# The blocked triangular inverse of a gated delta rule, with half the columns per level and a transposed copy in place of a second product

**Trace summary.** The page is one execution under the profiler, slowest core; times in us unless marked ns, Lnnn a source line. Parts: engine busy times, 40 slices in busy tenths (PEclk is TensorE's granted clock), DMA queues, the critical chain, the costliest instruction groups (busy, mean ns, idle before and its releaser), DMA issues. The chain is left out here.

```text
span 2753.6 us, 37277 instructions
## 1 busy us (share of the span) xinstructions
PE 2534.8 (92%) x14028; PEld 1843.3 (67%) x14028; DVE 1457.9 (53%) x2690; ACT 692.0 (25%) x1306; POOL 793.1 (29%) x655
## 2 busy tenths in 40 slices
PE   8999996999798889588869997899999999999999
PEld 5555554899644444255548775687888888888887
DVE  4565644566256655133434533357877877871132
ACT  2434421232245556333321102212100000000000
POOL 0101101355133444343407312034323323311530
PEclk9999998899899999799989998999999999999999
DMA  6011013211521002777734303232111111122345
GB/s 221 26 50 51 26 50 122 77 45 55 158 75 56 23 21 66 239 266 253 246 138 157 127 16 122 92 115 68 46 46 33 45 46 38 40 84 101 145 152 91
DMA packets 205092, 263.59 MB, mean 96 GB/s; under 512 B 58673, under 2 KB 134962, under 8 KB 204530
## 3 DMA queue, kind: packets, MB, share of 16 engines
q1 hardware_dynamic: 181730, 188.33, 21.6%
q0 software_dynamic: 16928, 60.96, 6.2%
q10 hardware_dynamic: 6256, 11.93, 1.4%
HBM read 227.55 MB, written 37.81 MB: 96 GB/s over the span
## 5 line engine op out<-in xcount | busy, mean ns | idle before, releaser
L3495 PE MATMUL tr_bank<-ahead_turned,ahead_main 128*128 128x272 f32 x1056 | 249.3, 392 | 1.4 <-issue 1.4
L3556 PE MATMUL tr_bank<-tr_early,ahead_turned 128*128 128x272 f32 x1056 | 242.3, 392 | 0.0
L3495 PEld LDWEIGHTS tr_bank<-ahead_turned,ahead_main 128*128 128x128 f32 x1056 | 200.6, 190 | 43.0 <-issue 1.8
L3556 PEld LDWEIGHTS tr_bank<-tr_early,ahead_turned 128*128 128x128 f32 x1056 | 200.6, 190 | 41.4
L1105 PE MATMUL front_wide<-front_w_nat,front_x 128*128 128x512 f32 (+1 forms) x576 | 224.2, 546 | 0.0
L1105 PEld LDWEIGHTS front_wide<-front_w_nat,front_x 128*128 128x128 f32 x576 | 109.4, 190 | 107.5 <-issue 95.7
L3246 POOL TENSOR_TENSOR tr_early<-tr_early,tr_small 128x1088 f32<-128x1088 f32 x22 | 54.7, 2488 | 382.0 <-DVEq L4015 382.0
L1874 POOL TENSOR_SCALAR pa_s_win<-pa_s_win,pa_sums 128x640 f32<-128x640 f32 (+4 forms) x64 | 104.5, 1648 | 175.9 <-DVEq L1991 175.9
L1091 PE MATMUL front_acc<-front_x,front_w_c 128*128 128x364 f32 (+1 forms) x480 | 150.1, 472 | 0.0
L1091 PEld LDWEIGHTS front_acc<-front_x,front_w_c 128*128 128x128 f32 x480 | 92.3, 192 | 56.8 <-issue 3.1
L2516 PE MATMUL ns_cc<-ahead_turned,ns_wab 64*64 64x256 f32 x2048 | 120.3, 394 | 3.3 <-issue 3.0
(11 more groups left out here) (599 smaller groups left out, 5043.5 us busy)
## 6 DMA issues: line engine op xcount, KB each, us to landing
ahead_main<-in_cache_kv SPq DMA_DIRECT2D x136, 256.0 KB, 4.2
ahead_turned<-in_w_down SPq DMA_DIRECT2D x40, 704.0 KB, 4.3
ahead_main<-in_w_up SPq DMA_DIRECT2D x44, 512.0 KB, 4.7
ahead_main<-in_cache_kv POOLq DMA_DIRECT2D x80, 256.0 KB, 4.7
ns_last<-in_cache_kv POOLq DMA_DIRECT2D x40, 256.0 KB, 4.8
ahead_main<-in_cache_memT POOLq DMA_DIRECT2D x2, 4096.0 KB
tr_early<-in_cache_memV POOLq DMA_DIRECT2D x2, 4096.0 KB
front_w_c<-in_w_chan SPq DMA_DIRECT2D x12, 512.0 KB, 3.5
```

Source lines behind the costliest of these rows:

```text
L3495: mm = pe.matmul(out[:, h, :], w[:, k, :], b[:, k, cols], start=(k == 0), stop=(k == KD // 2 - 1))
L3556: mm = pe.matmul(out[:, h, :], w[:, f_, :], b[:, f_, cols], start=(f_ == 0), stop=(f_ == FH - 1))
```

**Old kernel.**

| | us |
|---|---|
| median of 3 runs | 2749.58 |
| the profiled execution | 2755.34 |
| its span in the trace | 2753.6 |
| PE busy over the span | 2534.8 (92%) |
| PE busy from 500 to 555 us | 54.43 of 55 |
| PE busy from 608 to 655 us | 47.00 of 47 |
| DVE busy from 608 to 655 us | 31.06 of 47 |
| POOL busy from 608 to 655 us | 23.73 of 47 |
| ACT busy from 608 to 655 us | 15.66 of 47 |

**Reference program.**

```
# A = I + L, L strictly lower triangular, from decays and key products
# T = inverse(A);  u = T @ (beta * v);  w = T @ (beta * exp(g) * k)
# step: v_new = u - w @ S;  o = q_dec @ S + qk @ v_new
#       S = S * exp(g_last) + k_dec.T @ v_new
```

**Change tried.** At each level only the right-hand block of every pair of blocks changes in Z. The change forms Y and the update of Z for those columns alone (64 of 128 per head), packs them side by side, and subtracts them from those columns of Z. The product that updated X is gone: at the start of the next level, behind Y, TensorE transposes all of Z into the Z bank, and VectorE copies the changed (left) blocks of it into X. That copy is now waited for by this level's product for Z, and no longer by its Y. At level 6 a 64 x 64 transpose feeds X in the same way. In VectorE's order the copy stands at the head of the next level, behind the other work of the level before, where the subtraction from X stood at once behind that from Z.

```diff
-        Y = several("Y", 2)
+        Y = several("Y", 2, (P, H, P // 2))
...
+        def blocks_at(ap, l, odd):
+            return ap.rearrange("p (j e n) -> p j e n", e=2, n=1 << l)[:, :, odd, :]
+
+        def joined(ap, l):
+            return ap.rearrange("p (j n) -> p j n", n=1 << l)
+
+        def near(b):
+            return b[:, 0:2 * P]
+
+        def hf(h):
+            return slice(h * P // 2, (h + 1) * P // 2)
+
+        LEFT, RIGHT = 0, 1
...
                 def y_product(t, l):
                     s = slot(t)
                     pe.wait_ge(z_ready[s], z_at(t, l - 1))
+                    if l == 6:
+                        for h in range(H):
+                            mm = pe.matmul(a_bank[s][LO, h * P + 64:(h + 1) * P], bm_of(t)[HI, h, LO], Z[s][HI, h, HI], start=True, stop=True)
+                        mm.then_inc(y_done[s], 1)
+                        for h in range(H):
+                            mm = pe.transpose(z_bank[s][LO, h * P:h * P + 64], Z[s][LO, h, LO], ident[LO, LO])
+                        mm.then_inc(x_done[s], 1)
+                        return
+                    pe.wait_ge(tm_ready[s], z_at(t, l))
+                    for h in range(H):
+                        mm = pe.matmul(near(a_bank[s])[:, hf(h)], tm[s][:, h, :], blocks_at(Z[s][:, h, :], l, RIGHT), start=True, stop=True)
+                    mm.then_inc(y_done[s], 1)
+                    if l > 1:
+                        for h in range(H):
+                            mm = pe.transpose(z_bank[s][:, hd(h)], Z[s][:, h, :], ident[:, :])
+                        mm.then_inc(x_done[s], 1)
+
+                def zx_products(t, l):
+                    s = slot(t)
+                    pe.wait_ge(y_ready[s], e_at(t, l))
                     if l == 1:
                         pe.wait_ge(x0_ready[s], nth(t) + 1)
                     else:
                         pe.wait_ge(x_ready[s], x_at(t, l - 1))
...
-                    per_head(z_bank[s], lambda h: X[s][:, h, :], lambda h: Y[s][:, h, :]).then_inc(z_done[s], 1)
-                    if l == 5:
-                        for h in range(H):
-                            mm = pe.matmul(a_bank[s][LO, h * P:h * P + 64], Y[s][LO, h, LO], X[s][LO, h, LO], start=True, stop=True)
-                        mm.then_inc(x_done[s], 1)
-                    elif l < last_level(t):
-                        per_head(a_bank[s], lambda h: Y[s][:, h, :], lambda h: X[s][:, h, :]).then_inc(x_done[s], 1)
+                    for h in range(H):
+                        mm = pe.matmul(near(z_bank[s])[:, hf(h)], X[s][:, h, :], Y[s][:, h, :], start=True, stop=True)
+                    mm.then_inc(z_done[s], 1)
...
-                        act.activation(flat(Y[s]), a_bank[s][:, :], ACT.Copy).then_inc(y_ready[s], 1)
+                        act.activation(flat(Y[s]), near(a_bank[s]), ACT.Copy).then_inc(y_ready[s], 1)
...
-                        dve.tensor_tensor(flat(Z[s]), flat(Z[s]), z_bank[s][:, :], ALU.subtract).then_inc(z_ready[s], 1)
+                        z = blocks_at(flat(Z[s]), l, RIGHT)
+                        dve.tensor_tensor(z, z, joined(near(z_bank[s]), l), ALU.subtract).then_inc(z_ready[s], 1)
...
                     if l == 5:
-                        dve.tensor_tensor(X[s][LO, :, LO], X[s][LO, :, LO], heads_of(a_bank[s], LO)[:, :, LO], ALU.subtract).then_inc(x_ready[s], 1)
+                        dve.tensor_copy(X[s][LO, :, 0:32], heads_of(z_bank[s], LO)[:, :, 0:32]).then_inc(x_ready[s], 1)
                     else:
-                        dve.tensor_tensor(flat(X[s]), flat(X[s]), a_bank[s][:, :], ALU.subtract).then_inc(x_ready[s], 1)
+                        dve.tensor_copy(blocks_at(flat(X[s]), l, LEFT), blocks_at(z_bank[s][:, :], l, LEFT)).then_inc(x_ready[s], 1)
...
+                        if l > 1:
+                            take_x(a, l - 1)
+                            take_x(b, l - 1)
                         take_z(a, l)
-                        take_x(a, l)
                         take_z(b, l)
-                        take_x(b, l)
...
+                    take_x(a, 5)
+                    take_x(b, 5)
                     scores_out(a)
```

More of the change, by code:

```diff
@@ L345, in y_product @@
                         pe.wait_ge(x_ready[s], x_at(t, l - 1))
-                    if l == 6:
-                        for h in range(H):
[L348 to L356, removed]
                     if l == 1 and nth(t):
@@ L360, in zx_products @@
                         for h in range(H):
-                            mm = pe.matmul(z_bank[s][LO, h * P + 64:(h + 1) * P], X[s][LO, h, LO], Y[s][LO, h, HI], start=True, stop=True)
+                            mm = pe.matmul(z_bank[s][LO, h * P + 64:(h + 1) * P], X[s][LO, h, LO], Y[s][LO, h, :], start=True, stop=True)
                         mm.then_inc(z_done[s], 1)
                         return
-                    per_head(z_bank[s], lambda h: X[s][:, h, :], lambda h: Y[s][:, h, :]).then_inc(z_done[s], 1)
-                    if l == 5:
-                        for h in range(H):
-                            mm = pe.matmul(a_bank[s][LO, h * P:h * P + 64], Y[s][LO, h, LO], X[s][LO, h, LO], start=True, stop=True)
-                        mm.then_inc(x_done[s], 1)
-                    elif l < last_level(t):
-                        per_head(a_bank[s], lambda h: Y[s][:, h, :], lambda h: X[s][:, h, :]).then_inc(x_done[s], 1)
+                    for h in range(H):
+                        mm = pe.matmul(near(z_bank[s])[:, hf(h)], X[s][:, h, :], Y[s][:, h, :], start=True, stop=True)
+                    mm.then_inc(z_done[s], 1)
                 def solve(t):
@@ L561, in take_y @@
                     if l == 6:
-                        act.activation(Y[s][LO, :, HI], heads_of(a_bank[s], LO)[:, :, HI], ACT.Copy).then_inc(y_ready[s], 1)
+                        act.activation(Y[s][LO, :, :], heads_of(a_bank[s], LO)[:, :, HI], ACT.Copy).then_inc(y_ready[s], 1)
                     else:
-                        act.activation(flat(Y[s]), a_bank[s][:, :], ACT.Copy).then_inc(y_ready[s], 1)
+                        act.activation(flat(Y[s]), near(a_bank[s]), ACT.Copy).then_inc(y_ready[s], 1)
                 def fill_corner(t):
```

**Outcome.** Run time went up by 0.72%.

The changed kernel took 2772.59 us (median of 6 executions, 2768.95 to 2778.91), the kernel before 2753.39 us beside it. The ratio is 1.0072, 95% interval 1.0058 to 1.0086: slower by 0.7%. The profiled execution has a span of 2768.0 us, 14.4 more than before. The whole difference arises in the delta stage: before the change its first matmul started at 461.42 us and the next stage's first transpose at 719.82; after it they start at 462.11 and 737.75. The stage is 17.2 us longer, and some 3 us come back later.

The account below looks back on a forecast made before the run. TensorE was taken to bound the delta stage: about 17 us saved by transposes, 0 for halved columns, less 11 us of waits for the copy into X, net 6 us, giving 2742 us, 0.3% faster; range 2732 to 2752 us.

Parts of the forecast that it names:

- The sign: Whole kernel: forecast faster, 2742 us, 0.3%; chances faster by over 0.5% 0.18, within 0.5% 0.77, slower by over 0.5% 0.05.
- The second product becomes a transpose: Delta stage, TensorE: one pass per head, four transposes 0.44 us, 0.45 less than a product; about 17 us saved in all.
- Halving the columns saves nearly nothing: Delta stage, products for Y and Z: the weights set a pass's time, 109 to 111 ns; saving counted as 0.
- TensorE will idle: Delta stage, waits for VectorE's copy into X: some 2.7 us in each first three pairs, 3 more in the first.
- 17 less 11 is 6 us: Delta stage net: 17 us of TensorE time saved less 11 us of waits, 6 us, giving 2742 us, 0.3% faster.
- The way to a slower kernel: First three pairs: copy waits of 4 to 5 us at several levels, 25 us, stage start delayed; about 2758 us.

**Why the prediction was wrong.**

**Outcome.** Forecast was 2742 us (2732 to 2752), 0.3% faster; measured were 2772.59 us, ratio 1.0072. The sign was wrong.

**The main cause.** TensorE's granted clock fell from 2.4 to 1.2 GHz four times in the delta stage (at about 532, 593, 614 and 665 us of the profile), where the kernel before held 2.4 GHz from 516 us to the end of it. Over a whole execution the changed kernel spends 293 us at the lower level (mean clock 0.947 of a 2771 us span, six executions), the kernel before 225 us (0.959 of 2751, thirteen later executions); the levels are two, so this is twice the missing share of the clock, times the span. The four falls are 55 of the 68 us. The 68 us cost half of that, 34 us. All else together made the kernel 14 us shorter, and 34 - 14 = 20 us is the measured difference of the spans.

**What brings the clock down.** Two parts of the change together: idle time, because the product for Z waits for a copy into X that stands behind other work of VectorE (8.5 us in six waits, 1.2 to 2.3 us each), and thin passes around it, 64 columns streamed where the load of 128 weight columns sets the pace. With the copy alone moved to ScalarE, the waits gone and the 64 columns and transposes kept, the kernel took 2733.04 us (ratio 0.992) and was at the lower level for 225 us. With all 128 columns formed again and the waits kept, it took 2745.35 us (0.9982) and 231 us. With both undone and only the transposes left it took 2732.22 us (0.9928) and 217 us. So either one undone returns nearly all of the clock, and the waits cost little without the thin passes; not nothing, since the trace with 128 columns has two falls in the first pair, of 7 and 14 us. With the changed kernel left as it is, but useless products put into the idle times, it took 2755.94 us and 252 us: less than 2772.59, though the copy came as late and TensorE did more. There the falls behind the waits of the second and third pair are gone, while the one at 532 us in the first pair stays; that it is TensorE's idle time, and not the late copy in some other way, is shown for the second and third pair alone.

**Step by step.**

- *The second product becomes a transpose, and this saves about 17 us of TensorE time.* Right. A group of four products took 0.89 us, four transposes 0.45. With only this part of the change kept (128 columns, the copy on ScalarE) the kernel took 2732.22 us against 2751.8; 16.6 us of that are the shorter work, 4 us a little less time at the lower level. The transposes did not lower the clock by themselves: with 64 columns and the copy on ScalarE it was 1.00 from 570 to 694 us with transposes at every level from 2 on. The Trainium skill, "TensorE: Matmul & The Clock Gate", section "Part 4: PE-mode transpose", says that a transpose does not count as a busy engine in the same way for the clock; by that rule alone a fall would be expected among them, and the run just named shows none in those 124 us.
- *Halving the columns saves nearly nothing.* Right: 105 to 108 ns a pass against 111, some 3 us in all (20 groups a pair: ten at 0.84 and ten at 0.865 instead of 0.89 us, times four pairs); between the two kernels with the copy on ScalarE it was 4.7 us.
- *TensorE will idle 1.2 us at level 3 of the inverse, 1.0 at level 5 and 0.5 at level 6 in each of the first three of the four pairs of tiles, and 3 us more in the first: 11 us in all.* Nearly right in place and size: 1.26 and 1.23 us at levels 3 and 5 in the second pair, 1.26 and 1.22 in the third, 1.20 and 2.33 at levels 2 and 3 in the first, 8.5 us in total. The waits at level 6 and at level 5 of the first pair did not come.
- *17 less 11 is 6 us, 0.3% faster.* This is the step that failed. The sum has no term for the clock: the matmuls' durations were all taken at the granted clock of the kernel before, as if the clock were no part of what the change acts on. The missing term measured 34 us. What the sum did price came out better than forecast: 17 and 3 us of shorter passes less 8.5 of waits are 11.5 us, and all but the clock measured 14; the 2.7 us between are not accounted for. The profile before gave warning. There 32 passes of 16 columns against 128x128 weights ran at full clock from 496.78 to 500.27 us, TensorE had not been idle since 490.60, and at 501 us the clock fell; the next 32, from 503.19 to 509.87 us, ran at 1.2 GHz with TensorE busy throughout.

```profile
503.00:510.00 7.00, 7.00 (x35) 7.00 (x34) 0.00 (x0) 0.60 (x1) 2.64 (x3) 0.50 0.01 2
```

The columns are length, busy time of PE, PEld, DVE, ACT and POOL, and then the clock, 0.50.
- *The way to a slower kernel: longer waits, 25 us, ending at 2758 us.* Right sign, wrong mechanism. The waits were short. What they and the thin passes set off cost four times as much as they did: 34 us of clock against 8.5 us of idling.

**What stays open.** Why the clock fell in the first pair at 532 us even with the idle time filled to 0.4 us: the products of the sample tile around it are small too (64x64 weights, 64 rows), and no run took them apart from the rest. Whether the transposes have a part beside the 64 columns is open for the second and third pair: with products with the identity in their place the kernel took 2767.76 us, but the waits there shrank to 0.2 us as well, and in the first pair the clock fell without them. Idle time at full width was tried only with the transposes in place, where the second and third pair kept 1.00 through waits of 1.1 to 1.4 us and the first pair did not. Each trace is of one execution, and which falls another execution took is known only from its mean clock.

**What to carry to other kernels.**

Price a change on TensorE in two terms: passes at the present clock, and what it does to the clock; read the granted clock by stretch in both traces before reading anything else, since a busy share of 100% looks the same at 1.2 and 2.4 GHz. Narrowing the moving side of a matmul whose full weights set the pace saved 3 to 6% of a pass here, and with it the clock fell behind waits of 1.2 us that it had mostly survived at full width. When a result is moved from a wait that comes long after to one that comes at once (here X, from the next level's first product to this level's last), give its copy to an engine that has nothing standing ahead of it: here that alone turned 0.7% slower into 0.8% faster.

**What the runs showed of the hardware that was not expected.**

- A wait of 1.2 to 1.3 us was followed by a fall to 1.2 GHz when passes of 64 columns and transposes surrounded it, in three of the four places of the second and third pair; with 128 columns and waits of 1.13 to 1.44 us in the same places there was none.
- The clock fell without idle time too: in the kernel before, at 501 us, right behind 32 passes of 16 columns against 128x128 weights, TensorE not having been idle since 490.60 us.
- A fall behind waits of 1.0 to 2.3 us lasted much longer than the wait: some 20, 7, 14 and 14 us in the changed kernel, and 7 and 14 us with 128 columns.
- Executions of one kernel differed in mean clock, so probably in which falls they took: with 128 columns and the late copy, six of ten took 2744 to 2745 us at a mean clock of 0.959 or 0.960, three 2757 to 2761 us at 0.954 or 0.955. Beside it the kernel before stayed within 2749.7 to 2757.4 us.
